# Sink attention on one core: pair maximum in one VectorE instruction, masks by TensorE products, and a new step order

## The edit

It does five things. In the units with sinks, the mask of every unit is now added by one bfloat16 product (`fill=None`), the ScalarE steps "mask" are gone, and the score products wait for the exponentials of the unit two before. The maximum of both units of a pair is one reduction over two PSUM banks and one TENSOR_TENSOR with four sinks; it waits for the scores of both units and releases both. In "scale", the two TENSOR_SCALAR of a first-tile unit are one TENSOR_TENSOR with the reciprocals broadcast. The three lists of the stage are in a new order. The three lists of the tail after the first feed-forward block are in a new order.

```diff
 class Units: def maximum(self, dve, ch, i):
+        if u["sink"] is not None:
+            dve.wait_ge(K.scores_ready.sem, self.sc0 + i + 2)
+            c, h, bank = u["cols"][0], u["sink"], self.banks[i]
+            top = K.neg_max[:, c:c + 4]
+            both = K.psum[:, bank:bank + 2, :].rearrange("p h (a n) -> p h a n", a=2)[:, :, :, 0:u["size"]]
+            ch.do(nc.vector.tensor_reduce(top.rearrange("p (a h) -> p h a", h=2), both, AX.X, ALU.max, negate=True))
+            nc.vector.tensor_tensor(top, top, K.neg_sinks[:, h:h + 4], ALU.min).then_inc(K.masked_scores.sem, 2)
+            return
         dve.wait_ge(K.scores_ready.sem, self.sc0 + i + 1)
-        m = nc.vector.tensor_reduce(top, self.pair(i), AX.X, ALU.max, negate=True)
-        if u["sink"] is not None:
-            ch.do(m)
-            h = u["sink"]
-            m = nc.vector.tensor_tensor(top, top, K.neg_sinks[:, h:h + 3:2], ALU.min)
-        m.then_inc(K.masked_scores.sem, 1)
+        nc.vector.tensor_reduce(top, self.pair(i), AX.X, ALU.max, negate=True).then_inc(K.masked_scores.sem, 1)
 def scale(self, dve, ch, p):
-            for a, col in enumerate(u["cols"]):
-                probs = self.probs[:, i % 3, a, 0:u["size"]]
-                m = nc.vector.tensor_scalar(probs, probs, K.sums[:, col:col + 1], None, ALU.mult)
+            if u["size"] == P:
+                probs, (c0, c1) = self.probs[:, i % 3, :, 0:P], u["cols"]
+                m = nc.vector.tensor_tensor(probs, probs, K.sums[:, c0:c1 + 1:c1 - c0].unsqueeze(2).broadcast_to(
+                    [P, 2, P]), ALU.mult)
+            else:
...
 def sink_mixer(K, a, tail):
-                                  fill=K.window16[:, P:SEQ] if t == 0 else K.window16[:, :],
+                                  fill=None,
```

More of the change, by code:

```diff
@@ L1187, in after_mlp_0_act @@
     yield "lead_high", 1, 0
+    yield "high", 0, 0
+    yield "lead_high", 1, 1
     yield "copy", 0, 0
-    yield "lead_high", 1, 1
-    yield "high", 0, 0
     yield "copy", 0, 1
     yield "copy", 1, 0
+    yield "copy", 1, 1
     yield "high", 0, 1
     yield "high", 1, 0
-    yield "copy", 1, 1
     yield "high", 1, 1
@@ L1201, in after_mlp_0_dve @@
     yield "lead_low", 0, 0
+    yield "lead_low", 0, 1
     yield "update", 0, 0
+    yield "stats", 0, 0
     yield "update", 0, 1
-    yield "stats", 0, 0
     yield "stats", 0, 1
     yield "spread", 0
+    yield "centre", 0, 0
+    yield "update", 1, 0
     yield "centre", 0, 1
-    yield "centre", 0, 0
     yield "normal", 0, 0
-    yield "lead_low", 0, 1
+    yield "stats", 1, 0
+    yield "update", 1, 1
     yield "normal", 0, 1
-    yield "update", 1, 0
-    yield "update", 1, 1
-    yield "stats", 1, 0
     yield "stats", 1, 1
+    yield "spread", 1
+    yield "centre", 1, 0
+    yield "low", 0, 0
+    yield "normal", 1, 0
     yield "lead_low", 1, 0
[L1217 to L1220, removed]
     yield "lead_low", 1, 1
@@ L2038, in pe_steps @@
         yield "dense", 0, 1, 1, range(2, 4)
-        yield "dense", 1, 0, 0, range(2)
         yield "dense", 1, 0, 1, range(2)
         yield "dense", 1, 0, 1, range(2, 4)
+        yield "dense", 1, 0, 0, range(2)
         yield "tiles", 0
@@ L2050, in pe_steps @@
         yield "dense", 1, 1, 1, range(2, 4)
+        yield "turn", 0
         yield "scores", 2
-        yield "turn", 0
+        yield "dense", 2, 0, 0, range(2)
         yield "dense", 2, 0, 1, range(2)
-        yield "dense", 2, 0, 0, range(2)
+        yield "dense", 2, 0, 1, range(2, 4)
+        yield "tiles", 3
+        yield "dense", 2, 0, 0, range(2, 4)
         yield "turn", 1
-        yield "tiles", 3
-        yield "dense", 2, 0, 1, range(2, 4)
         yield "scores", 4
+        yield "dense", 2, 1, 0, range(2)
         yield "turn", 2
-        yield "dense", 2, 0, 0, range(2, 4)
-        yield "dense", 2, 1, 0, range(2)
-        yield "values", 0
+        yield "dense", 2, 1, 0, range(2, 4)
+        yield "turn", 3
         yield "scores", 6
-        yield "turn", 3
-        yield "dense", 2, 1, 0, range(2, 4)
-        yield "turn", 4
         yield "dense", 2, 1, 1, range(2)
         yield "dense", 2, 1, 1, range(2, 4)
+        yield "turn", 4
+        yield "values", 0
+        yield "values", 2
+        yield "tiles", 4
+        yield "tiles", 5
         yield "turn", 5
-        yield "values", 2
+        yield "scores", 8
         yield "turn", 6
-        yield "tiles", 4
+        yield "out", 0, 0, 1
         yield "turn", 7
-        yield "scores", 8
-        yield "out", 0, 0, 1
-        yield "tiles", 5
         yield "values", 4
-        yield "values", 6
         yield "scores", 10
@@ L2081, in pe_steps @@
         yield "out", 0, 1, 1
+        yield "out", 0, 1, 0
         yield "turn", 9
-        yield "out", 0, 1, 0
+        yield "values", 6
         yield "scores", 12
@@ L2087, in pe_steps @@
         yield "turn", 11
+        yield "scores", 14
         yield "values", 8
+        yield "turn", 12
+        yield "out", 1, 1, 0
+        yield "turn", 13
         yield "values", 10
[L2090 to L2094, removed]
         yield "out", 1, 0, 1
         yield "turn", 14
+        yield "out", 1, 1, 1
         yield "turn", 15
@@ L2125, in act_steps @@
         yield "high", 6, 0
-        yield "high", 6, 1
-        yield "turn", 0
+        yield "sink", 1
         yield "scores", 2
         yield "scores", 3
-        yield "mask", 4
-        yield "mask", 5
-        yield "sink", 1
+        yield "tiles", 3
+        yield "turn", 0
         yield "turn", 1
-        yield "tiles", 3
+        yield "high", 6, 1
         yield "scores", 4
+        yield "turn", 2
         yield "scores", 5
-        yield "mask", 6
-        yield "mask", 7
         yield "sink", 2
-        yield "turn", 2
+        yield "high", 7, 0
         yield "turn", 3
+        yield "high", 7, 1
         yield "scores", 6
@@ L2144, in act_steps @@
         yield "sink", 3
-        yield "high", 7, 0
+        yield "zturn", 0
         yield "turn", 4
-        yield "high", 7, 1
+        yield "tiles", 4
         yield "turn", 5
-        yield "mask", 8
-        yield "mask", 9
-        yield "zturn", 0
         yield "turn", 6
-        yield "tiles", 4
-        yield "turn", 7
         yield "scores", 8
         yield "scores", 9
-        yield "mask", 10
-        yield "mask", 11
         yield "sink", 4
         yield "tiles", 5
+        yield "turn", 7
         yield "high", 8, 0
-        yield "zturn", 1
         yield "turn", 8
         yield "scores", 10
+        yield "sink", 5
         yield "scores", 11
-        yield "sink", 5
-        yield "mask", 12
-        yield "mask", 13
         yield "turn", 9
         yield "high", 8, 1
+        yield "zturn", 1
         yield "turn", 10
@@ L2173, in act_steps @@
         yield "scores", 13
+        yield "sink", 6
         yield "turn", 11
[L2175 to L2178, removed]
+        yield "high", 9, 0
+        yield "high", 9, 1
         yield "turn", 12
         yield "scores", 14
+        yield "sink", 7
         yield "scores", 15
-        yield "sink", 7
         yield "turn", 13
-        yield "high", 9, 0
+        yield "zturn", 2
         yield "turn", 14
@@ L2187, in act_steps @@
         yield "zturn", 3
-        yield "high", 9, 1
         yield "given",
@@ L2251, in dve_steps @@
         yield "scale", 7
+        yield "zturn", 2
         yield "low", 9, 0
-        yield "zturn", 2
+        yield "low", 9, 1
         yield "zturn", 3
-        yield "low", 9, 1
         yield "given",
@@ L2372, in _ @@
                 at.exponentials(act, *args)
-            elif step == "mask":
-                at.fill(act, *args)
             elif step == "turn":
```

39 lines of the change are left out of this document (16 added, 23 removed).

## The computation

```
x = layer_norm(ALPHA * x + squared_relu_mlp(x), ...)        # second stage and its tail
x = x + sigmoid(x @ w_gate + b_gate) * (p @ w_proj)         # third stage
q = partial_rope(x @ w_q + b_q)   # 16 query heads of 64, 4 heads share a key/value head
scores = q @ k.T * 64 ** -0.5     # each query sees itself and the 127 before it
scores = where(valid, scores, -inf)
m = maximum(max(scores), sink)    # one learned sink per query head
e = exp(scores - m)
probs = e / (sum(e) + exp(sink - m))
x = layer_norm(ALPHA * x + (probs @ v) @ w_o + b_o, ...)
```

## The kernel as it stood

| what | value |
|---|---|
| three runs | 1156.5, 1157.05, 1157.37 us; median 1157.05 us |
| the profiled execution | 1156.82 us, of which the span of the instructions is 1155.1 us |
| PE busy | 1146.2 us, 99% of the span |
| VectorE (DVE) busy | 802.7 us, 69% |
| ScalarE (ACT) busy | 624.2 us, 54% |
| granted TensorE clock | 1.0 of full speed (2.4 GHz) in the whole span |

### One profiled run, no edit

The page is one execution under the profiler, slowest core; times in us unless marked ns, Lnnn a source line. Parts: engine busy times, 40 slices in busy tenths (PEclk is TensorE's granted clock), DMA queues, the critical chain, the costliest instruction groups (busy, mean ns, idle before and its releaser), DMA issues.

```text
span 1155.1 us, 16799 instructions
## 1 busy us (share of the span) xinstructions
PE 1146.2 (99%) x6609; PEld 965.7 (84%) x6609; DVE 802.7 (69%) x1161; ACT 624.2 (54%) x954; POOL 40.1 (3%) x64
## 2 busy tenths in 40 slices
PE   9999999999999999999999999999999999999998
PEld 8888888888887788888888888888778888888887
DVE  6679655657888875565688665667788776565666
ACT  5555544444468554454547544456495875445455
POOL 2000000000000000000000000000102000000000
PEclk9999999999999999999999999999999999999999
DMA  8656565555544456556546555654553355655550
GB/s 281 221 208 220 170 209 187 180 195 205 204 158 146 153 186 215 185 179 205 196 152 210 185 168 197 198 191 142 200 191 110 121 177 180 208 189 191 171 180 37
DMA packets 119966, 210.82 MB, mean 183 GB/s; under 512 B 8320, under 2 KB 67024, under 8 KB 119888
## 3 DMA queue, kind: packets, MB, share of 16 engines
q1 hardware_dynamic: 119344, 209.35, 53.8%
q10 hardware_dynamic: 544, 0.40, 0.1%
HBM read 208.68 MB, written 1.05 MB: 182 GB/s over the span
## 4 chain that ended last, share of the span: by engine, by line
PE 96%; ACT 2%; DVE 1%; DMA 1%; issue 1%; ACTq 0%; DVEq 0%
PE psum L356 13%; PE psum L357 13%; PE psum L358 13%; PE psum L447 13%; PE psum L422 9%; PE psum L450 7%; PE psum L364 5%; PE psum L365 5%; PE psum L425 5%; PE psum L370 5%; PE psum L1006 1%; PE psum L1667 1%; PE psum L1705 1%; PE psum L1729 1%; DMA ring<-in_w_in 1%
## 5 line engine op out<-in xcount | busy, mean ns | idle before, releaser
L308 DVE TENSOR_TENSOR w_both<-ring,w_both 128x2048 fp32r<-128x2048 f32 x129 | 295.2, 2290 | 205.8 <-ACT w_both L299 205.7
L299 ACT ACTIVATE w_both<-ring 128x2048 fp32r<-128x2048 f32 x129 | 246.8, 1916 | 184.7 <-PE psum L358 134.8
L356 PE MATMUL psum<-w_both,hidT_high 128*128 128x512 f32 x432 | 168.7, 390 | 0.0
L358 PE MATMUL psum<-w_both,hidT_low 128*128 128x512 f32 x436 | 168.7, 388 | 0.0
L357 PE MATMUL psum<-w_both,hidT_high 128*128 128x512 f32 x432 | 168.6, 390 | 0.0
L447 PE MATMUL psum<-xT,w_both 128*128 128x512 f32 x640 | 159.9, 392 | 0.0
L447 PEld LDWEIGHTS psum<-xT,w_both 128*128 128x128 f32 x640 | 116.4, 189 | 21.6
L339 DVE TENSOR_TENSOR w_both<-ring,w_both 128x1024 fp32r<-128x1024 f32 (+4 forms) x97 | 115.6, 1214 | 12.3 <-ACT w_both L329 11.9
L329 ACT ACTIVATE w_both<-ring 128x1024 fp32r<-128x1024 f32 (+4 forms) x97 | 99.4, 1059 | 26.9 <-PE psum L358 14.3
L422 PE MATMUL psum<-xT,w_both 128*128 128x512 f32 x448 | 112.0, 392 | 0.0
L356 PE MATMUL psum<-w_both,xT 128*128 128x512 f32 (+4 forms) x256 | 97.4, 381 | 0.0
(11 more groups left out here) (381 smaller groups left out, 1648.5 us busy)
## 6 DMA issues: line engine op xcount, KB each, us to landing
ring<-in_mlp_w_up SPq DMA_DIRECT2D x32, 1024.0 KB, 5.4
ring<-in_mlp_w_down SPq DMA_DIRECT2D x32, 1024.0 KB, 5.0
ring<-in_ffn_wg SPq DMA_DIRECT2D x44, 512.0 KB, 3.7
ring<-in_ffn_wu SPq DMA_DIRECT2D x44, 512.0 KB, 4.8
ring<-in_ffn_wd SPq DMA_DIRECT2D x22, 1024.0 KB, 4.9
ring<-in_ple_w_gate SPq DMA_DIRECT2D x12, 1024.0 KB, 4.9
ring<-in_w_in SPq DMA_DIRECT2D x10, 1024.0 KB, 5.3
ring<-in_a_w_in SPq DMA_DIRECT2D x8, 1024.0 KB, 10.6
```

What stands on the lines that cost most here:

```text
L299: K.nc.scalar.activation(parts_of(K, n)[0][:, 0:w], K.ring[:, n % SLOTS, 0:w], ACT.Copy).then_inc(K.high_ready, 2)
L308: K.nc.vector.tensor_tensor(low[:, 0:w], K.ring[:, n % SLOTS, 0:w], high[:, 0:w].bitcast(F32), ALU.subtract).then_inc(K.low_ready, 2)
L356: nc.tensor.matmul(out, x[0], w[0], start=start, stop=False)
L358: return nc.tensor.matmul(out, x[1], w[0], start=False, stop=stop)
```

## Forecast, written ahead of the run

PE, busy 1146.2 of 1155.1 us, was taken as the bound. Masks +2.18, holes -1.67 and kind changes +0.05 gave +0.56, taken as +0.5: 1156.8 + 0.5 = 1157.3 us, range 1155.4 to 1158.9.

## Timing with the edit

The kernel needs nearly the same time, 0.14% more.

The changed kernel takes 1158.36 us (median of 20 runs, 1157.93 to 1158.77), the kernel before 1156.66 (20 runs, 1156.41 to 1157.37): ratio 1.0014, 95% interval [1.0008, 1.0020]. That is within the 0.2% of the forecast's "no change" and inside its range, 1.1 us above its 1157.3. The profiled execution took 1157.93 us (span 1156.2), 1.11 more than that of before.

The account below looks back on a forecast made before the run.

Parts of the forecast that it names:

- no change: Whole kernel: difference within about 0.2%, 2.3 us, of the time before; chance 0.87.
- Masks: Stage, PE: bfloat16 mask products for all units add 2.18 us, between +1.31 and +2.3.
- rival A: Stage: all PE holes close, -1.0 us, 1155.8; with cheap 512-column masks (far end) -1.8, 1155.0; chance 0.2.
- The maximum: Stage, VectorE: joint reduction over 1024 elements takes 1.22 us; VectorE saves 2.1 us, hidden as far as no one waits.
- Rival B: Every pair: two-bank reduction slower than forecast, deciding from about 2.0 us; at 2.4 us +3.7, 1160.5 us; chance 0.07.
- The scaling: First-tile units: one TENSOR_TENSOR of 0.42 us replaces two TENSOR_SCALAR of 0.28; turn some 0.1 us earlier.
- The holes: Stage, PE: the new order leaves 1.5 us of waits instead of 3.17, a gain of 1.67 us.
- Rival D: Stage: holes only moved, all 3 us stay, +2.2 us, 1159.0 us; chance 0.06.
- The tail after the feed-forward block: Ahead of the stage: PE's first turn at about 293.8, x ready about 293.2, 0.6 us left, PE pays nothing.
- Rival C: Tail: a later second-tile update uses up the 0.6 us of slack, some +0.5 on top, 1157.8 us; chance 0.05.
- The sum: Whole: masks +2.18, holes -1.67, changes of kind between matmuls +0.05, giving +0.56; taken as +0.5 us.
- the walk: Stage: step-by-step simulation of the three engine lists with trace durations and 0.045 us signal time; summed to +0.56 us.

Follow-up runs that it names:

- order_fill: Changed kernel with ScalarE masks and each unit's own maximum again, and a searched step order for the stage: 1157.99 us, ratio 1.0013 to the kernel before.
- order_given: order_fill with step "given" moved ahead of the stage's last turn of the values, order searched again: 1155.29 us, ratio 0.9987 to the kernel before.
- order_given_pad: order_given with 160 long-met semaphore waits added in the second feed-forward block: 1156.03 us, ratio 0.9993 to the kernel before.

## Review

### Why the prediction was right, and where it was short

- **Masks**, +2.18 forecast: the two products of a second-tile pair start 0.226 to 0.227 us apart (0.218 taken), those of a first-tile pair 0.119 to 0.120 (0.109). 8 x 0.227 + 8 x 0.120 - 4 x 0.109 = +2.34. The value nearest to the row of the same kind was right to 0.16 us; the lower bound, 512 columns for the price of 256, is out, and with it the far end of rival A.
- **The maximum**: 1222 ns for 1024 elements in two banks, 1.22 forecast, and 691 against 0.69. Rival B, slow reductions from 2.0 us on, is false; the line through 256 and 512 elements goes on.
- **The scaling**: 421 ns, as the nearest row. By the rule of the Trainium skill that was weighed (VectorE: DVE Perf Modes, "The perf-mode tier table") the merge had to win by the fixed part alone. The trace agrees: two TENSOR_SCALAR of 282 ns became one TENSOR_TENSOR of 421. What that is worth to PE no run shows.
- **The holes**, 1.5 forecast. Start to start, less the step between the same two kinds of matmul where nothing waits: the rotation 1.03 - 0.31 = 0.72 (0.73 forecast), scores 8 0.30 - 0.20 = 0.10 (0.10), scores 14 0.69 - 0.20 = 0.49 (0.32), values 14 0.48 - 0.26 = 0.22 (0.33), values 10 and turn 15 none, as forecast: 1.53 in all. Rival D, all holes stay, is false. Every place was right; two sizes were off by 0.1 to 0.2 against each other.
- **The tail after the feed-forward block**: update at 291.18 (291.2 forecast), x ready at 293.18 (293.2), the first turn at 293.77 (293.8), no wait. Rival C is false.

```profile
291.18 0.69 DVE L918 SCALAR_TENSOR_TENSOR z<-x,psum 128x512 f32<-128x512 f32 x1 [0.46 <-PE psum L358]
...
292.44 0.74 DVE L952 SCALAR_TENSOR_TENSOR x<-z,rstd,rows 128x512 f32<-128x512 f32 x1
```

```profile
293.77 0.60 PE L1006 MATMUL psum<-ident,x 128*128 128x128 f32 x4
```

- **The sum**: +0.56 in the walk, +0.59 in the trace. That they agree to 0.03 is partly luck: with the products at +2.34 and 1.53 us of holes left of 3.17 the same sum gives 2.34 - 1.64 + 0.05 = +0.75, and counted from the first scores (-0.10) the stage costs +0.69. What was short is the silent step from the stage to the whole, that what is behind the stage only moves with it. In the profiled execution the two pauses add 0.40 and 0.36 and the load wait takes back 0.32; small steps make the rest of +1.12. Nothing in the prediction counted PE's instructions. Between the medians the difference is 1.70 us, more than three times the +0.5 of the forecast: the profiled execution of before lies 0.16 above its median of 20 runs and that of the changed kernel 0.43 below its own. What these 0.59 us are made of no profile shows.
- **Rival A** (all holes close, 1155.8 us) is false: 1.53 us of holes stayed. Whether its gain of 1.0 would have reached the end is not shown. In order_fill VectorE's chain in the next tail swallowed a larger gain, but there "given" stood later; in the changed kernel the chain hangs on PE's "given" (0.59 us later on PE, 0.60 later on VectorE), and would have moved with it. The prediction read the tail ahead of the stage with care and the one behind it not at all.
- The parts have the signs that the sum gave them, but the split between them was not forecast: in the old order the products cost 1.35 and the joint maximum 1.37, in the new order the joint maximum costs 0.15, which is within the 0.2 us of the columns. That VectorE has 2.1 us less to do is, as the prediction said, worth what someone waits for: nothing.

### What to carry to other kernels

When an engine that is 99% busy gets a stage done earlier, look at the next meeting point before counting the gain: an engine with 69% load can be without a break exactly there, and then its chain has to start earlier, not only PE's work end earlier. An edit that costs the bound engine work and an order that wins it back should be tried apart; here the new order, with the merged scaling that was never tried apart, did all the good, and the other two edits were its burden. For differences of a few tenths of a percent, compare also the unchanged stages: adding or removing instructions shifts the blocks in which the program is fetched.

### What the runs showed of the hardware

PE's program comes in blocks of 256 instructions (53 transfers of 16 KB for 13,594 records), and a border at the end of a burst of 128 matmuls, with the 256 instructions ahead of it run in 2.1 to 2.9 us, can stop PE for 0.37 to 0.78 us from start to start. Where these 256 took 3.3 us or longer there was no stop. The profile calls it "issue", but not every "issue" is one: order_given has 0.48 us of it at 366.4 us, at no border. All such stops in seven kernels stood at PE's instruction 9921 or 10432, or in the kernel with 256 more at 10688; with order_given_pad's shift there was none. A wait that has long been met cost nothing that the trace shows where PE runs products of 512 columns: 232 of them between 420 and 700 us left PE's starts within 0.01 us.
